# Hybrid decoder step: the prompt attention's narrow query tiles placed between pairs of wide heads instead of at the end

## The edit

The order of the units changes, nothing else. Before, on core 0: all units of tile 6, 7, 5, 4, 3, 2, 1, 0. After: the eight units of tile 6; then twelve times one narrow unit and one pair of wide units. The narrow ones come in the order of tiles 0 (2 units), 1 (2), 2 (4), 3 (4), the pairs in the order of tiles 7 (4 pairs), 5 (4), 4 (4). Units, groups, slots and buffers are made from this list by the same code as before.

```diff
 def attention_units(tiles):
-    order = [tiles - 2, tiles - 1] + list(reversed(range(tiles - 2)))
-    return [(i, h) for i in order for h in range(0, HM, HEADS[i])]
+    def of(some):
+        return [(i, h) for i in some for h in range(0, HM, HEADS[i])]
+
+    wide = [i for i in (tiles - 1, *reversed(range(tiles - 2))) if HEADS[i] == 1]
+    if not wide:
+        return of([tiles - 2, tiles - 1, *reversed(range(tiles - 2))])
+    narrow = of(i for i in range(tiles) if HEADS[i] > 1)
+    pairs, units, placed = of(wide), of([tiles - 2]), 0
+    for n in range(0, len(pairs), 2):
+        until = -(-len(narrow) * (n + 2) // len(pairs))
+        units += narrow[placed:until] + pairs[n:n + 2]
+        placed = until
+    return units
```

## The program it belongs to

```python
def prompt_attention(q, k, v):
    ...
    def blk(args):
        qi, bi = args                                   # one tile of 128 queries
        s = jnp.einsum('bqhd,bkhd->bhqk', qi, k, preferred_element_type=F32)
        qpos = bi * qb_size + jnp.arange(qb_size)
        s = jnp.where(kpos[None, :] <= qpos[:, None], s, -jnp.inf)
        p = jax.nn.softmax(s, axis=-1)
        return jnp.einsum('bhqk,bkhd->bqhd', p.astype(v.dtype), v)
```

## Baseline

| | core 0 |
|---|---|
| measured time, median of 3 | 839.11 us (838.64 to 839.27) |
| the profiled execution: time / span | 838.04 us / 836.1 us |
| TensorE matmul busy | 781.7 us, 93% of the span |
| VectorE / ScalarE / GpSimd busy | 478.1 / 419.1 / 169.3 us |
| value products, first to last start | 402.8 to 548.8 us |
| TensorE busy and granted clock, 490 to 500 us | 10.00 us, 1.00 |
| the same, 510 to 520 us | 7.62 us, 0.83 |
| the same, 540 to 550 us | 7.69 us, 1.00 |
| the longest span of another core | 754.8 us (core 2) |

### Profiler output for the unedited kernel

How to read it: one execution, slowest core, us unless ns; L and a number is a source line. 1 busy time by engine, 2 the same in 40 slices (tenths; PEclk the granted TensorE clock), 3 DMA queues, 4 the chain that set the end, 5 groups by cost and what they waited for, 6 DMA issues and landing times. The chain is left out here.

```text
span 836.1 us, 11552 instructions; the slowest of 8 cores (30.5 to 836.1 us)
## 1 busy us (share of the span) xinstructions
PE 781.7 (93%) x4444; PEld 620.6 (74%) x4444; DVE 478.1 (57%) x768; ACT 419.1 (50%) x661; POOL 169.3 (20%) x186
## 2 busy tenths in 40 slices
PE   5999999998999878997999998979999899999996
PEld 3878899776777777896667766758888688887872
DVE  5441212266355545997666666763324477789982
ACT  5431124576111353666544554543324459999990
POOL 2510000000122221333113122422100223252200
PEclk9999999999999997999999999989999999999999
DMA  8933223213122373000700000047222553121240
GB/s 290 319 55 64 55 72 108 76 38 110 64 67 82 101 234 76 20 13 5 248 1 2 1 1 2 2 134 219 73 79 76 154 139 98 53 72 55 75 178 29
DMA packets 69010, 74.03 MB, mean 89 GB/s; under 512 B 5442, under 2 KB 53714, under 8 KB 68946
## 3 DMA queue, kind: packets, MB, share of 16 engines
q1 hardware_dynamic: 64050, 66.32, 26.7%
q10 hardware_dynamic: 4896, 6.89, 2.3%
HBM read 58.23 MB, written 14.96 MB: 88 GB/s over the span
## 5 line engine op out<-in xcount | busy, mean ns | idle before, releaser
L786 PE MATMUL l_pz<-l_w_even_high,l_x_even_high 128*128 128x512 f32 (+2 forms) x256 | 95.9, 375 | 13.5 <-DVE l_w_even_low L197 12.3
L2815 PE MATMUL l_rg_u<-l_x_odd_high,l_rg_w_parts 128*128 128x512 f32 x320 | 102.4, 391 | 3.3 <-DVE l_x_odd_low L197 3.3
L786 PE MATMUL l_pz<-l_w_even_low,l_x_even_high 128*128 128x512 f32 (+2 forms) x256 | 93.2, 364 | 0.0
L786 PE MATMUL l_pz<-l_w_even_high,l_x_even_low 128*128 128x512 f32 (+2 forms) x256 | 93.2, 364 | 0.0
L989 PE MATMUL l_scores<-l_KT,l_QT 96*128 96x512 f32 (+3 forms) x192 | 74.4, 515 | 1.8 <-ACT l_KT L1141 1.8
L2815 PEld LDWEIGHTS l_rg_u<-l_x_odd_high,l_rg_w_parts 128*128 128x128 f32 x320 | 60.1, 188 | 16.8 <-DVE l_x_odd_low L197 4.0
L786 PEld LDWEIGHTS l_pz<-l_w_even_high,l_x_even_high 128*128 128x128 f32 x256 | 49.2, 192 | 23.1 <-DVE l_x_even_low L197 10.1
L2815 PE MATMUL l_rg_u<-l_x_odd_low,l_rg_w_parts 128*128 128x512 f32 x160 | 62.5, 391 | 0.0
L1344 POOL TENSOR_SCALAR l_att_diag<-l_ident,l_att_rden 128x128 f32<-128x128 f32 x64 | 37.7, 602 | 118.6 <-DVE l_att_rden L1402 116.1
L1363 ACT ACTIVATE l_pr<-l_scores,l_score_maxima 128x896 f32<-128x896 f32 (+7 forms) x64 | 47.0, 738 | 20.9 <-DVE l_score_maxima L1000 20.1
L197 DVE TENSOR_TENSOR l_w_even_low<-l_w_even,l_w_even_high 128x512 fp32r<-128x512 f32 (+2 forms) x40 | 23.5, 619 | 55.6 <-ACT l_w_even_high L192 55.5
(11 more groups left out here) (288 smaller groups left out, 1757.4 us busy)
## 6 DMA issues: line engine op xcount, KB each, us to landing
l_w_even<-in_w_in_even SPq DMA_DIRECT2D x24, 256.0 KB, 3.3
l_out_w_raw<-in_w_out_even SPq DMA_DIRECT2D x8, 512.0 KB, 4.9
l_out_res<-in_x_p SPq DMA_DIRECT2D x8, 512.0 KB, 4.3
mid_l_x_mid<-l_out_y SPq DMA_DIRECT2D x8, 512.0 KB, 2.9
l_out_w_raw<-in_w_in_odd SPq DMA_DIRECT2D x7, 512.0 KB, 6.2
l_qm<-in_x_p SPq DMA_DIRECT2D x6, 512.0 KB, 8.7
l_out_w_late<-in_w_out_odd SPq DMA_DIRECT2D x3, 1024.0 KB, 13.3
l_x_even_low_space<-mid_l_cqk SPq DMA_DIRECT2D x8, 320.0 KB, 5.0
```

Source lines behind the costliest of these rows:

```text
L786: mm = pe.matmul(z[:, 0, 0:n], x[:, k, i * P:(i + 1) * P], w[:, m % PARTS, 0:n], start=(k == 0 and part == 0), stop=(k == KC - 1 and part ...
L2815: mm = pe.matmul(out, w[:, k, :], x[:, k, ts], start=(k == 0 and part == 0), stop=(k == KC - 1 and part == 2))
```

## A guess before measuring

TensorE was taken to bound the attention on core 0. From 839.1 us, 10.7 us of removable waits and clock loss were subtracted and 14.1 us of new waits added: 842.5 us, range 837.5 to 847.0 us.

## On the chip

Run time went up by 1.6%.

The changed kernel takes 850.80 us (median of 4 runs, 849.33 to 856.47) against 838.88 us before (838.39 to 839.27): a ratio of 1.0155, 95% interval 1.0108 to 1.0202, so it is slower by 1.1 to 2.0%. Core 0 still ends last; its span went from 836.1 to 848.3 us.

A forecast was written before the change was run, and what follows sets the result against it.

The forecast's parts named there:

- the mechanism and where it acts: Core 0 attention: one wide unit's transposes and scores cannot cover a narrow unit's chain; TensorE waits 0.5 to 1.7 us each.
- The rival: Core 0 attention: pairs cover the narrow units' chains, only the drain waits, about 829 us; faster by over 0.2% had chance 0.22.
- the added idle time: TensorE in core 0's attention: 13.3 us of new waits before narrow units plus about 0.8 us at the drain, 14.1 us.
- what stood to be removed: Near and in core 0's narrow tail: waits for exponentials and a result buffer, plus slow clock, about 10.7 us.
- the 8.8 us that were counted: TensorE waits near and in the narrow tail: 5.7 us for exponentials and 3.1 us for a freed result buffer.
- the old buffer wait: Where tile 4 meets tile 3: a 2.38 us wait for a result buffer, claimed to go in the new order.
- the clock credit: Stretch where tile 4 meets tile 3, granted clock 0.83: some 1.9 us to be removed, with no new clock loss added.

## Looking back

### Why the direction was right and the size was wrong

**The main cause.** The change made the kernel slower, 850.80 against 838.88 us, because placing one narrow unit before each pair of wide units leaves every third slot of TensorE's program without value products, in the very iteration in which the next narrow unit's scores are masked, reduced and exponentiated. TensorE waits there for exponentials: its idle time in the attention went from 6.2 to 16.3 us, which is 10.1 of the 10.8 us by which the attention grew. With the narrow units' products moved into the empty slot, and the order left as it was, the idle time was 3.5 us and the kernel took 834.55 us. With the old order and a pair's products put into one slot, so that empty slots arise without narrow units among them, the kernel took 844.47 us against 839.32.

**Right: the mechanism and where it acts.** The prediction said that TensorE would have only one wide unit's transposes and scores to cover a narrow unit's chain, and would wait before each of the later narrow units. It did, in the places and in the order of size that were said: forecast 0.5, 1.4, 0.8 and 1.7 us for tiles 0, 1, 2 and 3, measured 0.67, 1.62 to 1.63, 0.82 to 1.04 and 1.73 to 1.84. The rival, that the pairs cover the chains and the time falls to 829 us, did not come about.

**Mis-sized: the added idle time.** It was put at 14.1 us, 13.3 of waits before eleven narrow units and 0.8 at the end of the attention; measured are 16.3 us: 15.1 before the narrow units, 0.2 before a wide one and 1.1 at the end. The chains themselves, from a unit's mask to its transposes, were estimated right or slightly too long (3.55 us for tile 3, where the changed kernel's trace has 3.43). What the sum left out stands ahead of them. It counted TensorE's cover from the start of the transposes of the unit before, but the chain only from the mask, and in the changed kernel the mask of each of the eleven units begins 0.2 us after those transposes do (512.27 and 512.47 us for a tile 3 unit). Eleven times 0.2 is 2.2 us; with chains a little shorter than estimated, the waits came out 1.8 us higher, and the whole added idle time 2.2 us.

**Wrong: what stood to be removed.** The prediction took the old kernel's 5.7 us of waits for exponentials as waits of the narrow tail. This row of TensorE's timeline of the kernel before shows that half of it is the wait for the very first exponential, ahead of which no other unit stands; it is 2.78 us in the changed kernel too:

```profile
396.56 0.98 PE L1299 MATMUL l_att_pt<-l_ident,l_pr 128*128 128x128 f32 x7 [2.78 <-ACT l_pr L1363]
```

The idle time from that row on was 6.2 us, not the 8.8 us that were counted: 2.6 us.

**Wrong: the clock.** The prediction credited 1.9 us for a slow stretch that would vanish with the old buffer wait, and added no new one, since short waits had left the clock at 1.00. The old stretch, about 1.6 us by its single lines, did vanish, but two new ones came inside the interleaved part, and a third stood at the start of the attention (length, busy time of PE, PEld, DVE, ACT and POOL, then the granted clock):

```profile
397.00:404.00 7.00, 6.92 (x28) 4.77 (x29) 3.20 (x9) 3.32 (x8) 1.20 (x2) 0.76 0.94 366
528.00:534.00 6.00, 6.00 (x53) 4.33 (x53) 2.53 (x9) 2.77 (x6) 1.19 (x2) 0.72 0.00 1
552.00:556.00 4.00, 4.00 (x21) 2.51 (x18) 1.64 (x5) 1.03 (x4) 1.19 (x2) 0.57 0.00 0
```

From single lines (scores of 1.35 us that took 2.50, transposes and products beside them) the two new stretches cost about 1.6 us each. The one at the start added about 1.4 us of busy time, over a wait of 0.5 us that the kernel before has there; it came before the first narrow unit and cannot be the order's. Together that is about 4.7 us, near the 4.9 us by which TensorE's busy time was lower with the narrow units' mask left out, where the granted clock was 1.00. Less the old stretch that makes 3.1 us, yet the busy time rose by only 0.6 us over the kernel before (2.5 us worse than the credit of 1.9). So some 2.5 us were given back elsewhere. The busy time also fell, by 2.7 us at the same granted clock of 0.99, when empty slots were made in the old order; why it is shorter with empty slots is not shown.

With the narrow units' mask left out the waits fell by 5.0 us but the time by 10.5 us. So waits and clock go together here, but how much clock loss comes with the order in every run stays open: there is one profile of each kernel, and the changed one's runs spread over 7.1 us. Core 0's mean granted clock was 0.973 to 0.981 in its four runs and 0.975 to 0.984 in 22 runs of the kernel before.

**The account.** The prediction was 3.4 us (842.5 less 839.1). Added: 2.2 us of idle time, 2.6 us that were not there to be removed, 2.5 us of busy time in place of the clock credit, and 1.4 us outside the attention (0.5 ahead, 0.9 behind) that nothing here explains. The attention starts between 395.35 and 399.18 us in the six profiles, so 0.5 us ahead of it is within what they differ by. That makes 12.1 us, beside 12.2 us in the profiled span and 11.9 us between the medians, above the forecast range of 837.5 to 847.0 us. The 2.5 us are no measure of the order alone, as they hold the slow stretch at the start.

The Trainium skill, "Perfetto Trace Analysis", section "Optimization Strategy", says that where the most-contended engine changes between regimes, interleaving the regimes may help. Wide and narrow units are two such stretches only in part, as TensorE stays the busiest engine in both (34.3 of 40 us from 510 to 550 us of the kernel before, VectorE next with 27.2). The runs here bear out only the "may": interleaving cost 11.9 us as the slots stood, and with the narrow products one slot later the interleaved and the sequential order took 834.55 and 834.51 us. The same section reads a gap that repeats for a stretch as a possible sign of too few buffers. The gap that repeats here (1.84 us, three times) was released by the exponentials, and shrank to 0.40 us with no buffer added.

### What to carry to other kernels

In a pipeline with fixed slots, changing the order of units of different kinds also changes which slots are empty or doubled: write down, for each unit, the work that stands between its scores and its transposes on the bound engine, and compare it with the unit's own chain on the other engines, both counted from the same event. Here that one subtraction gave each wait within 0.25 us, and most of what it missed was that the chain had been counted from an event 0.2 us later. Moving the narrow units' products by one slot took the kernel from 839.3 to 834.5 us in the old order, while the reordering alone cost time. Before counting a total of waits as removable, look at where its longest member stands: it may be the start of the stage.

### What was not expected of the hardware

The granted clock fell beside short pauses, but not after each of them. In the changed kernel TensorE waited 1.73 to 1.84 us four times in the tile 3 units, with nearly the same work between the waits: the scores after the waits that ended at 527.12 and 550.76 us took 2.50 us, those after the waits that ended at 515.90 and 539.75 us took 1.35 us. With the mask left out, four waits of 1.26 to 1.37 us at the same places left the granted clock at 1.00. The wait of 2.78 us at the start of the attention stands in all six profiles; in the 7 us behind it the granted clock was 0.76 in four of them and 1.00 in two (the kernel before, and the new order without the narrow units' mask). So whether a pause costs clock did not follow from its length alone here. The Trainium skill, "TensorE: Matmul & The Clock Gate", Part 1, states that the clock has two levels, 1.2 and 2.4 GHz; the trace agrees, as 2.50 and 1.35 us for the same scores stand near two to one. The means of 0.72 and 0.57 above are then mixtures of the two.
